# Storing v as one DRAM plane for each head pair, handing the attention output over by quarters, and sharing the odd S5 states between GpSimd and VectorE

**Trace summary.** One profiled execution on the slowest core, in us unless ns is written; L12 is line 12 of the kernel. 1 busy time (PEld: TensorE's weight loads), 2 busy tenths in 40 slices (PEclk: granted clock), 3 DMA queues, 4 the chain that ended last, 5 costly groups with the idle time before them and its releaser, 6 DMA issues.

```text
span 2401.7 us, 38894 instructions; the slowest of 8 cores (2368.4 to 2401.7 us)
## 1 busy us (share of the span) xinstructions
PE 2044.9 (85%) x12190; PEld 1016.9 (42%) x12190; DVE 1225.9 (51%) x2146; ACT 1045.5 (44%) x1423; POOL 826.6 (34%) x1050
## 2 busy tenths in 40 slices
PE   0499987999986776576766999999999999999996
PEld 0355543444432344344542444444444444444442
DVE  5433346888886966577853324343332424343322
ACT  2377763333314476576643324243333424233311
POOL 2267930110216578887642112121121212122101
PEclk9999998999998988888896999999999999999998
DMA  8699995656686778975579655637162554524140
GB/s 235 217 289 307 311 300 175 191 161 189 189 244 192 211 184 172 187 157 125 132 170 185 166 110 165 151 97 192 58 199 87 187 129 161 155 91 147 60 151 35
DMA packets 243733, 412.21 MB, mean 172 GB/s; under 512 B 109776, under 2 KB 144880, under 8 KB 228240
## 3 DMA queue, kind: packets, MB, share of 16 engines
q1 hardware_dynamic: 217664, 307.08, 45.7%
q0 software_dynamic: 19664, 82.48, 12.8%
q10 hardware_dynamic: 6208, 20.16, 2.7%
HBM read 351.41 MB, written 88.08 MB: 183 GB/s over the span
## 4 chain that ended last, share of the span: by engine, by line
PE 61%; DVE 11%; issue 8%; SPq 8%; DMA 6%; ACT 4%; DVEq 0%; ACTq 0%; POOL 0%; POOLq 0%
PE ps_h L1885 25%; PE ps_h L1908 13%; PE pj_ps L741 8%; PE ps_fr L1865 4%; SPq L522 2%; ACT pT L1163 2%; PE gr_ps L699 2%; PE ps_acc L1142 2%; DVE pT L1199 2%; DMA wam<-waT 2%; DVE t L919 1%; SPq L559 1%; DVE t L926 1%; PE ps_fr L1853 1%; PE ps_fr L1844 1%
## 5 line engine op out<-in xcount | busy, mean ns | idle before, releaser
L1885 PE MATMUL ps_h<-h2T,w 128*128 128x512 bf16 x2256 | 502.4, 380 | 6.8 <-ACT h2T L1980 4.7
L1807 POOL TENSOR_TENSOR sacc<-sacc,sqr 128x512 f32<-128x512 f32 x160 | 202.6, 1266 | 805.5 <-ACT sqr L1924 796.9
L1885 PEld LDWEIGHTS ps_h<-h2T,w 128*128 128x128 bf16 x2256 | 220.9, 98 | 283.3 <-issue 22.5
L2093 DVE TENSOR_TENSOR actT<-ps_h,silu 128x512 bf16<-128x512 f32 x176 | 121.8, 692 | 416.9 <-PE ps_h L1885 303.3
L1908 PE MATMUL ps_h<-actT,w_b 128*128 128x512 bf16 x1408 | 305.2, 379 | 0.0
L1998 ACT ACTIVATE silu<-ps_h 128x512 f32<-128x512 f32 x176 | 104.8, 596 | 383.1 <-PE ps_h L1885 381.9
L741 PE MATMUL pj_ps<-xn,win_b 128*128 128x512 bf16 x1088 | 250.9, 381 | 1.0 <-DVE vo L939 0.3
L1908 PEld LDWEIGHTS ps_h<-actT,w_b 128*128 128x128 bf16 x1408 | 137.7, 98 | 166.2
L1163 ACT ACTIVATE pT<-ps_s 128x1024 bf16<-128x1024 f32 x192 | 188.9, 1031 | 42.0 <-PE ps_s L1118 41.1
L1199 DVE TENSOR_TENSOR pT<-pT,maskT 128x1024 bf16<-128x1024 bf16 x192 | 147.3, 775 | 51.7 <-ACT pT L1163 47.9
L1142 PE MATMUL ps_acc<-pT,vd 128*128 128x128 bf16 (+1 forms) x1280 | 125.3, 240 | 45.2 <-DVE pT L1199 44.0
(11 more groups left out here) (232 smaller groups left out, 3177.9 us busy)
## 6 DMA issues: line engine op xcount, KB each, us to landing
xt<-xothT SPq DMA_DIRECT2D x48, 1024.0 KB, 13.2
w<-w1b SPq DMA_DIRECT2D x141, 256.0 KB, 3.2
w<-w3b SPq DMA_DIRECT2D x141, 256.0 KB, 3.9
xt<-xaT SPq DMA_DIRECT2D x24, 1024.0 KB, 14.3
Uc<-Us SPq DMA_DIRECT2D x64, 256.0 KB, 4.1
xq<-xres POOLq DMA_DIRECT2D x8, 2048.0 KB, 10.0
y_out<-xq POOLq DMA_DIRECT2D x32, 512.0 KB, 6.2
wam<-waT ACTq DMA_DIRECT2D x30, 512.0 KB, 11.2
```

The costliest lines, as they stand in the source:

```text
L1807: e.tensor_tensor(out=sacc[i % 2][:], in0=sacc[i % 2][:], in1=sqr[g % 2][:], op=ALU.add).then_inc(s_add, 1)
L1885: i = e.matmul(out=h_bank(tt, 2 * j + wi)[:], lhsT=w13[k % NW][:, wi, kc, :], rhs=h2T[:, kc, :], start=(kc == 0), stop=(kc == 7))
L2093: e.tensor_tensor(out=actT[:, j, :], in0=h_bank(tt, 2 * j + 1)[:], in1=silu[k % 2][:], op=ALU.mult).then_inc(s_act, 1)
```

**Old kernel.**

| what | before |
|---|---|
| device time, median of 3 runs | 2410.33 us (2403.86 to 2416.68) |
| profiled execution, slowest core (core 4) | span 2401.7 us |
| spans of the 8 cores | 2368.4 to 2401.7 us |
| busy, share of the span | PE 85%, DVE 51%, ACT 44%, POOL 34% |
| hardware DMA queue q1 | 217664 packets, 307.08 MB, 45.7% of 16 engines |
| DMA packets under 512 B, whole span | 109776 of 243733 |
| mean busy share of the DMA engines, 610 to 670 us (stage a) | 0.74 |
| the same, 670 to 730 us (end of stage a, start of c1) | 0.83 |
| the same, 960 to 1020 us (stage b) | 0.92 |
| VectorE busy, 1140 to 1200 us (stage c3) | 49.08 of 60 us |
| VectorE busy, 1080 to 1140 us (end of stage b) | 46.02 of 60 us |

**Reference program.**

```python
mod = (silu(c) @ w_ada + b_ada)              # shifts, scales and gates
h = rmsnorm(x, norm1_g) * (1.0 + sc1) + sh1
q, k, v, u = split(h @ w_in, ...)            # 512 columns each
q, k = rope(q), rope(k)
# 8 heads x 64; branches (window, dilation) (128,1), (512,4), (2048,16);
# the three branches are merged by their softmax denominators
attn = dilated_attention(q, k, v)
# 32 groups x 16 channels, 64 complex states a group, both directions:
#   h[t] = a * h[t-1] + b_bar u[t];  y = Re(c h)
ssm = s5_bidirectional(u, ...)
x = x + g1 * (concat([rmsnorm(attn), rmsnorm(ssm)]) @ w_o)
h = rmsnorm(x, norm2_g) * (1.0 + sc2) + sh2
x = x + g2 * ((silu(h @ w1) * (h @ w3)) @ w2)
y = rmsnorm(x, final_g)
```

**Modification.**

- `v_s` becomes four planes, one a head pair, of 132 values a position. Storing one tile takes four DMAs instead of one. Loading one pair's v takes one DMA a dilation (3 instead of 8): for dilation 4 a run is now 528 values, for dilation 16 it is 2,112 values, where both had 132; for dilation 1 it stays 132.
- The attention stores count on one semaphore for each quarter of the positions. A write to `acc16` waits only for the stores of its own quarter. SyncE adds itself to the boundary after stage b before the last pair's stores, and its users in stage c3 wait for the stores instead.
- Of the second head, bank 0 is copied from PSUM by VectorE, and bank 1 stays on ScalarE.
- Of the odd S5 states, quarters 0 and 1 of the groups stay on GpSimd in stage b, in four passes of 32 columns by 4 groups instead of passes of 8 by 16; quarters 2 and 3 are done by VectorE in stage c3 at g = 1 and g = 3, in instructions over 64 columns by 4 groups.
- Some semaphores are merged (`s_pcol`, `s_silu`, `s_tsp`, `s_mask`).

```diff
-    v_s = dint("v_s", [EXT, 528], BF16)
+    v_s = dint("v_s", [4, EXT, 132], BF16)
...
+        def stage_leave(e, name):
+            n_stage[name] += 1
+            e.drain().then_inc(bar, 1)
+
+        def stage_enter(e, name):
+            e.wait_ge(bar, 5 * n_stage[name])
...
                 e.wait_ge(s_v, 8 * (ti - NOTH + 1))
-                e.dma_start(out=v_s.ap()[t * TA:(t + 1) * TA, :].rearrange("(st p) n -> p st n", p=128),
-                            in_=v_o[b][:]).then_inc(s_qst[b], 16)
+                for p in range(4):
+                    e.dma_start(out=v_s.ap()[p, t * TA:(t + 1) * TA, :].rearrange("(st p) n -> p st n", p=128),
+                                in_=v_o[b][:, :, p * 132:(p + 1) * 132]).then_inc(s_qst[b], 16)
...
         def sp_b_v(e, p):
             i = p % 2
-            v0 = p * 132
+            v0 = p * EXT * 132
             e.dma_start(out=vd1[i][:].rearrange("p c r n -> p c (r n)"), in_=bass.AP(
-                v_s, v0 + (HALO - 64) * 528, [[528, 128], [128 * 528, 33], [1, 132]])).then_inc(s_va[i], 16)
-            for r in range(4):
-                e.dma_start(out=vd4[i][:, :, r, :], in_=bass.AP(
-                    v_s, v0 + (HALO - 256 + r) * 528, [[4 * 528, 128], [512 * 528, 9], [1, 132]])).then_inc(s_va[i], 16)
-            for c in range(3):
-                e.dma_start(out=vd16[i][:, c, :, :], in_=bass.AP(
-                    v_s, v0 + c * 2048 * 528, [[16 * 528, 128], [528, 16], [1, 132]])).then_inc(s_vb[i], 16)
+                v_s, v0 + (HALO - 64) * 132, [[132, 128], [128 * 132, 33], [1, 132]])).then_inc(s_va[i], 16)
+            e.dma_start(out=vd4[i][:].rearrange("p c r n -> p c (r n)"), in_=bass.AP(
+                v_s, v0 + (HALO - 256) * 132, [[4 * 132, 128], [512 * 132, 9], [1, 528]])).then_inc(s_va[i], 16)
+            e.dma_start(out=vd16[i][:].rearrange("p c r n -> p c (r n)"), in_=bass.AP(
+                v_s, v0, [[16 * 132, 128], [2048 * 132, 3], [1, 16 * 132]])).then_inc(s_vb[i], 16)
...
         def sp_b(e):
...
+                if p == 3:
+                    stage_leave(e, "sync")
-                e.wait_ge(s_evA, 16 * (p + 1))
+                e.wait_ge(s_evA, 20 * (p + 1))
                 e.wait_ge(s_evD, 8 * (p + 1))
                 for u in range(4):
...
-                                    in_=acc16[64 * h:64 * h + 64, h, c0:c0 + 1024]).then_inc(s_ao, 16)
+                                    in_=acc16[64 * h:64 * h + 64, h, c0:c0 + 1024]).then_inc(s_ao[u], 16)
...
-            e.wait_ge(s_ao, 1024)
+            stage_enter(e, "sync")
...
         def act_b(e):
...
-                    if kind == "d14" and gi in BANK_END[kind]:
+                    if kind == "d14" and gi == 7:
                         e.wait_ge(s_pvB, m + 1)
-                        if p and gi == 5:
-                            e.wait_ge(s_ao, 256 * p)
-                        ev14(e, e.activation, 1, u, gi // 6, func=AF.Copy).then_inc(s_evC, 1)
+                        if p:
+                            e.wait_ge(s_ao[u], 64 * p)
+                        ev14(e, e.activation, 1, u, 1, func=AF.Copy).then_inc(s_evC, 1)
...
         def dve_b(e):
...
                         if p and gi == 5:
-                            e.wait_ge(s_ao, 256 * p)
+                            e.wait_ge(s_ao[u], 64 * p)
                         ev14(e, e.tensor_copy, 0, u, gi // 6).then_inc(s_evA, 1)
+                        if gi == 5:
+                            e.wait_ge(s_pvB, m + 1)
+                            ev14(e, e.tensor_copy, 1, u, 0).then_inc(s_evA, 1)
...
         def pool_c2(e):
...
+            for k in range(2):
+                for dr in range(2):
+                    for c0 in (0, 32):
+                        f_in, f_sw, f_out = odd_aps(dr, k, c0, 32)
...
+        def dve_odd(e, k):
             for dr in range(2):
+                f_in, f_sw, f_out = odd_aps(dr, k, 0, 64)
+                n = 4 * (2 * (k - 2) + dr)
+                if n:
+                    e.wait_ge(s_fd, n)
+                e.tensor_tensor(out=oh[:], in0=f_in, in1=a32_bc(0, dr, k, 64), op=ALU.mult).then_inc(s_fd, 1)
+                e.tensor_tensor(out=oq[:], in0=f_sw, in1=a32_bc(1, dr, k, 64), op=ALU.mult).then_inc(s_fd, 1)
+                e.wait_ge(s_fd, n + 2)
+                e.tensor_tensor(out=oh[:], in0=oh[:], in1=oq[:], op=ALU.add).then_inc(s_fd, 1)
+                e.wait_ge(s_fd, n + 3)
+                e.tensor_tensor(out=f_out, in0=oh[:], in1=f_out, op=ALU.add).then_inc(s_fd, 1)
...
         def sp_c3(e):
+            sp_uown(e, 1)
+            for u in range(4):
+                e.wait_ge(s_ao[u], 256)
             e.dma_start(out=dent[:], in_=bass.AP(den_s, 0, [[256, 128], [1, 256]])).then_inc(s_den, 16)
-            sp_uown(e, 1)
...
         def dve_c3(e):
...
+                if g in (1, 3):
+                    dve_odd(e, 2 + g // 2)
```

More of the change, by code:

```diff
@@ L167, in build @@
         s_tab = sem("s_tab")
-        s_tsp = sem("s_tsp")
         s_xy = [sem(f"s_xy{i}") for i in range(2)]
@@ L227, in sp_0 @@
             e.wait_ge(s_a32, 9)
-            e.dma_start(out=P8_s.ap(), in_=P8[:].rearrange("p a q k -> p (a q k)")).then_inc(s_tsp, 16)
-            e.wait_ge(s_tsp, 16)
+            e.dma_start(out=P8_s.ap(), in_=P8[:].rearrange("p a q k -> p (a q k)")).then_inc(s_ld0, 16)
+            e.wait_ge(s_ld0, 256)
         def pool_0(e):
@@ L243, in pe_0 @@
             e.wait_ge(s_ld0, 240)
-            e.transpose(out=ps_cols[:], in_=stg[:], identity=ident_f[0:NCOLS, 0:NCOLS]).then_inc(s_pcol, 1)
+            e.transpose(out=ps_cols[:], in_=stg[:], identity=ident_f[0:NCOLS, 0:NCOLS]).then_inc(s_ppar, 1)
             e.wait_ge(s_ld0, 240)
@@ L279, in act_0 @@
             e.wait_ge(s_dv0, 1)
-            e.activation(out=silu_c[:], in_=cols[:, C_C:C_C + 8], func=AF.Silu).then_inc(s_silu, 1)
+            e.activation(out=silu_c[:], in_=cols[:, C_C:C_C + 8], func=AF.Silu).then_inc(s_th, 1)
             e.wait_ge(c_dv.sem, 2)
@@ L290, in act_0 @@
                              func=AF.Sin, scale=TWO_PI).then_inc(s_sin, 1)
-            e.wait_ge(s_ppar, 2)
+            e.wait_ge(s_ppar, 3)
             e.activation(out=CT[:].rearrange("p a q c -> p (a q c)"), in_=ps_c[:], func=AF.Copy).then_inc(s_sin, 1)
@@ L301, in dve_0_acc @@
             if kc == 0:
-                e.wait_ge(s_silu, 1)
+                e.wait_ge(s_th, 1)
             e.wait_ge(s_wr[kc % 6], 16 * (kc // 6 + 1))
@@ L329, in dve_0 @@
                                   in_=bass.AP(ldt2, 0, [[2, 32], [1, 2], [0, 64]])))
-            e.wait_ge(s_pcol, 1)
+            e.wait_ge(s_ppar, 1)
             e.tensor_copy(out=cols[:], in_=ps_cols[:]).then_inc(s_dv0, 1)
             e.tensor_scalar(out=bgh[:], in0=ps_cols[:, C_BG:C_BG + 4], scalar1=0.5, scalar2=None, op0=ALU.mult)
-            e.wait_ge(s_ppar, 1)
+            e.wait_ge(s_ppar, 2)
             c_dv.up(e.tensor_copy(out=lrli[:].rearrange("p a q -> p (a q)"), in_=ps_p[:, 0:96]))
             own()
-            e.wait_ge(s_th, 1)
+            e.wait_ge(s_th, 2)
             c_dv.up(e.tensor_tensor(out=th[:, 0, :], in0=lrli[:, 0, :], in1=th[:, 2, :], op=ALU.mult))
@@ L360, in dve_0 @@
                 e.wait_ge(s_sin, k + 1)
-                e.wait_ge(s_th, 33)
+                e.wait_ge(s_th, 34)
                 e.tensor_tensor(out=dst[:].rearrange("p q k -> p (q k)"), in0=flM, in1=flB, op=ALU.mult).then_inc(s_xp, 1)
@@ L404, in dve_0 @@
             dve_0_acc(e, 7)
-            e.wait_ge(s_ppar, 3)
+            e.wait_ge(s_ppar, 4)
             e.tensor_tensor(out=modc[:, 0:16], in0=ps_mod[:], in1=cols[:, C_BADA:C_BADA + 16], op=ALU.add).then_inc(s_dv0, 1)
@@ L910, in dve_a_tile @@
             if ei >= 2:
-                e.wait_ge(s_qst[b], 32 * (ei // 2) + 16 * min(ei // 2, 4))
+                e.wait_ge(s_qst[b], 80 * (ei // 2) + 16 * min(ei // 2, 4))
             u = unit0[ti]
@@ L969, in build @@
         NG = len(GROUPS)
-        s_mask = sem("s_mask")
         c_po = Count(sem("s_po"))
@@ L985, in build @@
         s_evD = sem("s_evD")
-        s_ao = sem("s_ao")
+        s_ao = [sem(f"s_ao{i}") for i in range(4)]
+        s_fd = sem("s_fd")
         psc = ExitStack()
@@ L1011, in build @@
             acc16 = sb("acc16", [128, 2, SEG], F32, pb)
-            fh = sb("fh", [128, 2, 8, 16], F32, pb)
-            fq = sb("fq", [128, 2, 8, 16], F32, pb)
+            fh = sb("fh", [128, 2, 32, 4], F32, pb)
+            fq = sb("fq", [128, 2, 32, 4], F32, pb)
             wos = [sb(f"wos{i}", [128, 1024], F32, pb) for i in range(2)]
@@ L1041, in pv_pieces, with evA_14, evA_16 @@
             return out
+        def evA_14(p, u, bank, h):
+            return 20 * p + 3 * u + (1 + h if bank == 0 else 3)
+        def evA_16(p, u, bank):
+            return 20 * p + 12 + 2 * u + bank + 1
         def sp_b_kq(e, p):
@@ L1090, in sp_b @@
                         e.dma_start(out=attn_s.ap()[2 * p + h, :, c0:c0 + 1024],
```

(61 more changed lines are left out.)

2 lines of the change are left out of this document (removed).

**After the run.** The edit cost 0.92% of the run time.

| | before | changed |
|---|---|---|
| device time, median | 2407.10 us (4 runs) | 2428.64 us (4 runs, 2425.21 to 2434.93) |
| ratio to before | 1 | 1.0092, 95% interval 1.0054 to 1.0130 |
| spans of the 8 cores in the profile | 2368.4 to 2401.7 us | 2392.1 to 2428.1 us |

A forecast was written before the change was run, and what follows sets the result against it. The prediction took three hand-overs, rather than arithmetic, to bound the kernel around the change. Its terms, 13 + 25 + 3 + 11 - 8 - 5 = 39 us saved, gave 2371 us, with a range of 2346 to 2396 us.

The forecast's parts named there:

- 5 us for these stores: Stage a: charge for the four-plane v store's 18,432 added packets of 264 B, with TensorE bounding the stage.
- 93 us of all engines: Stage a: DMA time of the 18,432 added packets at 81 ns each, spread over the stage's last 320 us.
- the strongest way to be slower: Small stores saturate DMA in stage a; tiles and c1's first loads some 60 us late, 2426 us; chance of slower 0.05.
- gains of 44 us: All forecast terms except stage a's 5 us charge: 13 + 25 + 3 + 11 - 8.
- the stores by quarters (25): Pair boundaries of attention: of 37.0 us that acc16 copies wait for stores, about 12 us remain, so 25 us go.
- the copy moved to VectorE (3): Attention: moving one copy of each unit from ScalarE to VectorE helps exponential-bound units by perhaps 3 us.
- 13 us were forecast from fewer v loads: Hand-over from c1 to attention: five of eight v loads vanish, taking 13 of about 26 us off.
- taking the last stores off the boundary: End of stage b: VectorE ends at 1129.59 us, the last store lands at 1142.0 us; saves 11 us.
- GpSimd would cap the gain: End of stage b: GpSimd ends only 13.0 us before the boundary opens, as late as VectorE, limiting the saving.
- 35 us off its odd states: Stage b: half of GpSimd's odd states leave, about 35 us by group costs of 1.4 us and less.
- 8 us were charged: Stage c3: odd states return as 16 VectorE instructions, about 11 us at 0.68 us each; charged 8 us.

**Why the prediction was wrong.**

The kernel was forecast at 2371 us and took 2428.64 us, 1.0092 (1.0054 to 1.0130) times the time before.

**Main cause: storing v in short runs packed against each other.** The change writes v to DRAM in runs of 264 bytes, each directly behind the next, where it had been 1,056-byte rows. With that layout alone in the kernel before, it took 2430.65 us, 1.0143 (1.0112 to 1.0173) times as long, and stage c1 began 38.2 us late in the mean of the cores (39.0 us in the changed kernel). With v back in rows and all else of the change kept, c1 began 1.5 us earlier than before and the time was 0.9990 (0.9974 to 1.0007) of before.

**The failing step: 5 us for these stores.** The prediction saw the 18,432 more and shorter runs and their DMA time (93 us of all engines), and then charged 5 us, because that time was spread evenly over 320 us at a busy share of 0.74 to 0.83 and TensorE bounds the stage. The measured price is 39.0 us. Its own numbers left no room: 93 us over 320 us is a share of 0.29, and even 0.74 + 0.29 is more than full engines. The 93 us were an estimate at the hardware queue's 81 ns a packet, while the stores go by GpSimd's software queue, whose packets grew by 576 and not by 18,432. The busy share was also an average over bursts: in 7.5 us slices it went from 0.0 or 0.2 to 0.9 before, and the stores come at the same point of each tile as the tile's other DMAs. What is queued beside a longer burst lands later: in the mean of the cores, a load of the tiles' input after 16.2 instead of 11.7 us, a load of weights after 13.8 instead of 11.0 us. The mean busy share of 0.68 on core 4 between 400 and 700 us rose only to 0.81, at 178 instead of 196 GB/s. The prediction had named this as the strongest way to be slower and put 2426 us on it; the mistake was its chance of 0.05. That this rival's time came out near is partly luck: it set a loss of 60 us against gains of 44 us, where the loss was 39.0 us and all other stretches together gained 18.6 us.

**What within the layout costs.** The number of DMAs does not: four stores a tile in 1,056-byte runs took 0.9989 (0.9973 to 1.0004). Runs of 264 bytes into the old rows delayed c1 by 18.3 us; packed into planes, by 38.2 us; in planes with 512 bytes a position, by 11.3 us. So about half of the price is the short run and about half is that its neighbours in the same DMA are packed against it. The Trainium skill ("DMA: Bandwidth & Descriptors", section "Why small descriptors are slow (HBM only)") has a fixed cost for each packet and descriptor; the first half agrees with that in direction, a store of 132 KB in 264-byte runs landing after 12.1 us and one in 1,056-byte runs after 9.3 us. The same page of the Trainium skill ("How a descriptor splits into AXI transactions") counts extra beats where a descriptor does not start 256-byte aligned, and says it of reads. Runs in the old rows and in packed planes mostly do not start so; if the rule held for writes too and were all, the two would be close, and 18.3 against 38.2 us is not. The measurement decides: something beyond that rule costs when short neighbours are written together. That neighbouring runs share a piece of memory fits the runs, but no run looked at the memory itself, so it stays argued. Nor did a run separate the wider spacing of the 512-byte planes from the aligned starts that came with it.

**How the delay reaches the end.** Visible first is VectorE, which waits 18.1 to 36.4 us a core for weight loads (0 to 4.1 us before). With these waits taken out of the changed kernel stage a ended 17.4 us earlier, but c1 began only 6.7 us earlier, as VectorE then waited up to 16.4 us at once for a v store; the time was 2416.78 us. That run also made the DMA engines busier (0.90 to 0.95 instead of 0.76 to 0.82) and put a wait for the weight loads ahead of c1, so the share of the delay that goes through the waits stays open.

**Attention: right.** 28 us were forecast for the stores by quarters (25) and the copy moved to VectorE (3). From the first exponential to the last product with v it fell by 32.8 us, from 272.4 to 239.6 us, and ScalarE's waits for attention stores from 37.0 to 2.7 us on core 4. It was 238.7 us with v in rows, so the merged loads have no part in it. No run separated the two parts. One thing was not forecast: TensorE's granted clock in this stretch rose from 0.91 to 0.97 of full speed in the mean of the cores once the three pauses at the pair boundaries were gone, and the same matmuls kept it busy for 183.7 instead of 189.9 us.

**Hand-over from c1 to attention: direction right, size off.** 13 us were forecast from fewer v loads. The issue did get about 12 us shorter on core 4, but the boundary's next waiter, VectorE at the end of c1, came right behind, and the hand-over gave 4.8 us. Even these are not clearly the merged loads' doing: with the planes alone and all eight loads a pair it was 4.1 us shorter than before.

**Hand-over from attention to c3: wrong sign.** 11 us were to be saved by taking the last stores off the boundary; it got 12.7 us longer (13.6 to 26.4 us). The gain was read from core 4, where GpSimd ended 13.0 us ahead of the boundary; on the other seven cores that was 2.8 to 6.7 us, so GpSimd was nearly last before anything changed. The prediction said that GpSimd would cap the gain, and took 35 us off its odd states. By the starts of their instructions, in the mean of the cores, these fell by 44.7 us, from 72.1 to 27.4 us, but the recurrence ahead of them grew from 173.4 to 198.8 us, so that GpSimd as a whole gained 19.3 us against 32.8 us of attention, and ended last. Its additions of 128x64 in the recurrence, before and in the changed kernel (core 4, groups by line):

```profile
L1444 POOL TENSOR_TENSOR hP<-hP,hQ 128x64 f32<-128x64 f32 x63 | 34.9, 553 | 9.0
```

```profile
L1471 POOL TENSOR_TENSOR hP<-hP,hQ 128x64 f32<-128x64 f32 x63 | 46.6, 740 | 9.0
```

The same instruction takes 740 instead of 553 ns in the mean, while VectorE is busy 198 of 241 us of attention instead of 201 of 280 us. The median hardly moved (581 to 587 ns) and the shortest not at all (317 and 318 ns). What grew is the number of long ones: 9 of the 63 took over 700 ns before, 10.7 us together, and 19 in the changed kernel, 24.7 us together. The mean was 713 ns with v in rows too, so it belongs to the other parts of the change and not to v. The Trainium skill ("GPSIMD Engine Reference", section "Specifications") says that GpSimd's access to SBUF is shared with VectorE and contended by VectorE instructions with two SBUF inputs; the masks are such instructions, and the trace agrees in direction. No run took VectorE's work away beside GpSimd, so this cause is not shown.

**Odd states on VectorE in c3: about right.** 8 us were charged; the stretch from c3's first GpSimd instruction to the first h2T grew by 11.7 us (10.7 us with v in rows). The 16 instructions take 0.69 to 1.3 us each, where 0.68 us was assumed.

The parts without the v layout were forecast at 31 us (25 + 3 + 11 - 8, with the 13 us for the loads left out). With v back in rows they came to 3.7 us in the mean span of the cores over all executions, and to no measurable change in the time of the slowest core. So even without the main loss the forecast of 2371 us would have failed, mostly by the hand-over from attention to c3, 14.7 us longer there instead of 11 us shorter.

**What to carry to other kernels.**

A layout that makes loads longer makes stores shorter: price the short side by the slices in which its DMAs fall, not by the mean busy share, and try the store layout alone first. Count a DMA's cost by its runs and by how its runs lie to each other, not by the number of DMAs. When a wait at a hand-over is removed, list who arrives next, on every core and not only on the slowest, and measure the engines that work beside the part that became denser.

**What the hardware showed that was not expected.**

- Stores in runs of 264 bytes cost about twice as much when the runs are packed against each other in DRAM as in rows 1,056 bytes apart (c1 38.2 against 18.3 us late), and less again at 512 bytes apart, each at a multiple of 512 bytes (11.3 us).
- The software queue's packet count does not follow the runs: 36 more v DMAs gave 576 more packets on q0 (19,664 to 20,240), 16 a DMA, though the stored runs rose from 6,144 to 24,576. A packet count is therefore no measure of a store from GpSimd. The engine time of q0 for each MB is a better one: between 400 and 700 us, in us of all 16 engines and the mean of the cores, it was 3.8 with rows of 1,056 bytes, 3.9 with 264-byte runs 512 bytes apart, 4.2 with them in the old rows and 4.8 with them packed, in the order of c1's delay.
- One and the same GpSimd addition of 128x64 took 553 ns in the mean beside the old attention and 740 ns beside the faster one, because 19 instead of 9 of its 63 cases took over 700 ns; the median stayed (581 and 587 ns).
